# Decoder step on eight cores: two more weight-tile slots, a reordered start, the first FFN's down projection walked bank by bank, and casts of the mix tiles on ScalarE

## The chip, the cores and the metric

The kernel runs on all eight NeuronCores of one Trainium2 chip (cores 0 to 3 on one die, 4 to 7 on the other). Each core works alone on its share of the tokens. The metric is device time in microseconds of the slowest core, as the median of several executions; lower is better. On each core five engines follow their own instruction lists and meet only at semaphores: TensorE (PE, with its weight loads as PEld), VectorE (DVE), ScalarE (ACT), GpSimd (POOL) and SyncE (SP), which issues most of the DMAs.

## The reference

One layer of a hybrid decoder, cut to what matters here:

```python
def ffn_half(x, g, wg, wu, wd):
    return x + 0.5 * swiglu(rms_norm(x, g), wg, wu, wd)      # swiglu: (silu(h@wg) * (h@wu)) @ wd

x = ffn_half(x, g_ffn1, w1_gate, w1_up, w1_down)             # d_model 1024, d_ff 2816
u = rms_norm(x, g_mix)
qkv, z, qm, gates = split_proj(u, w_in)                      # one projection, 6400 columns
a_out = dilated window attention of q, k, v;  b_out = causal pooling of z
c_out = cross-attention of qm into rms_norm(mem) @ w_mem_kv  # 256 memory tokens
x = x + merge(a_out, b_out, c_out, gates, w_oa, w_ob, w_oc, w_out)
x = ffn_half(x, g_ffn2, w2_gate, w2_up, w2_down);  y = rms_norm(x, g_final)
```

Inputs and outputs are float32.

## The kernel before, in words

**Layout.** Features lie on the 128 partitions, tokens along the free dimension. A core computes the first FFN, k and v for T = 704 token slots (its own 130 and those it attends to), in two halves of 352 columns, one PSUM bank each; everything from q on is done for its own 130 slots. `KD` = 8 is the number of 128-feature blocks of the model, `FT` = 22 that of the FFN.

**Weights.** All weights come as one stream of 209 tiles of 128x1024 float32 (512 KB), loaded by SP in order into a ring of `RING` = 4 slots plus a few further slots that borrow dead memory later on. SP loads tile t when the tile before it in the slot is released. Tiles 0 to 43 are gate and up of the first FFN in turn, 44 to 65 its down projection, 66 to 69 mem_k, 70 to 73 mem_v, 74 to 79 k, 80 to 85 q, 86 to 91 v, and so on.

**Three matmuls for one.** Where 704 columns are computed, a float32 product is made of a rounded part (float32r) and two bfloat16 corrections. So each tile is split before use: ScalarE rounds it (`split_one` of ScalarE, L885), VectorE subtracts (L1081) and casts the rounded part to bfloat16 (L1083). Activations are split in the same way (`gained_low`, L1090 and L1091; `hid_low`, L1119 and L1120). One 128x128 weight block against one half is one matmul of `high` (L551) and two of `corrections` (L554, L555). Tiles of the own-token part (from q on) are used raw, in plain float32 (L811).

**First FFN.** Loop over f = 0 to 21: "pair f" is the gate tile and the up tile of 128 FFN features; each of the four outputs (gate or up, left or right half) gets 8 highs and 16 corrections in one bank, a *block* below. Pairs alternate between banks 0 to 3 and 4 to 7. VectorE scales both by `rstd`, ScalarE applies Silu, VectorE multiplies. For pair 0 the activations x * gain are split on the way in, half by half; the sum of squares is made by ScalarE (8 squares) and GpSimd (`sum_squares`, L1419, 7 adds), and `slot_stats` turns it into `rstd`, which the eviction of pair 0 needs, in the middle of pair 1. The down projection runs twice over the 22 FFN features e, once for each half of the 1024 outputs: per feature 8 highs over the eight banks, then 16 corrections.

**Mix.** From there a list of jobs: 4 mem_k (j = 0 to 3), 4 mem_v (4 to 7), 8 k (8 to 15), 6 q (16 to 21), 13 v (22 to 34), then z, qm, gates, merge and the second FFN. The list `FETCH_HIGH[j]` says up to which tile ScalarE has rounded when it comes to job j, `FETCH_LOW[j]` the same for VectorE; both follow from when the slots come free. In the four mem_k jobs ScalarE also makes `mix_high` (the rounded u) and the squares of blocks 4 to 7 of the new x, GpSimd sums them, VectorE splits u.

## Time and profile before

| | |
|---|---|
| median of 3 executions | 909.38 us (908.32 to 911.53) |
| profiled execution: its time | 912.0 us |
| profiled execution: span of the slowest core (core 7) | 910.0 us |
| spans of the eight cores | 898.2 to 910.0 us |
| PE busy on core 7 | 870.4 us, 96% |
| DVE / ACT / POOL busy | 440.6 / 220.3 / 72.2 us |

The span is the time from the first to the last instruction of a core; some 2 us of the execution's time lie outside it. An engine's busy time is summed over the span. In a timeline row the first number is the start in us from the start of the span, the second the length, then engine, source line, operation, what it writes and reads with shapes, how many instructions the row merges, and in square brackets how long the engine sat idle before and whose event ended that. Matmuls overlap, so the distance from start to start is what one costs.

### The profile page before, as it was taken

The numbers are of one execution on the slowest core, as the hardware profiler recorded it, in microseconds if no ns is written. First come the engines' busy times: TensorE is split into PE (matmuls) and PEld (weight loads), VectorE is DVE, ScalarE is ACT, GpSimd is POOL, SyncE is SP. The second block draws the span as 40 slices with busy tenths as digits, with TensorE's granted clock in tenths as the row PEclk, the third lists the DMA queues.
The fourth block names the chain that finished last, engine by engine and source line by source line (L and its number), as shares of the span: only waits on it lengthen the run. The fifth ranks groups of instructions, "written<-read, shape, count | busy, mean of one in ns | idle before, by whom it ended". The sixth has DMA issues, their size and how long they took to land.

```text
span 910.0 us, 14220 instructions; the slowest of 8 cores (898.2 to 910.0 us)
## 1 busy us (share of the span) xinstructions
PE 870.4 (96%) x6240; PEld 714.6 (79%) x6240; DVE 440.6 (48%) x692; ACT 220.3 (24%) x319; POOL 72.2 (8%) x104
## 2 busy tenths in 40 slices
PE   4799999999999998999999959989999999999997
PEld 3577777777777776777777757878798899999996
DVE  6865454444444446555777986554433324111112
ACT  6431212121212122333344452021111130300010
POOL 1500000000000000000020030015144100000000
PEclk9899999999999999999999988989989999999999
DMA  7122222222222221222232234357967679999870
GB/s 237 47 71 70 71 71 70 70 70 70 71 70 73 77 82 48 70 71 71 70 123 77 78 123 139 108 205 159 330 150 215 230 238 305 302 304 300 290 255 24
DMA packets 52589, 125.12 MB, mean 137 GB/s; under 512 B 4331, under 2 KB 25979, under 8 KB 52239
## 3 DMA queue, kind: packets, MB, share of 16 engines
q1 hardware_dynamic: 49584, 113.03, 38.6%
q0 software_dynamic: 2944, 11.19, 4.5%
q8 instruction: 49, 0.80, 0.4%
q14 instruction: 12, 0.10, 0.0%
HBM read 119.29 MB, written 4.91 MB: 136 GB/s over the span
## 4 chain that ended last, share of the span: by engine, by line
PE 91%; DVE 6%; DMA 2%; issue 1%; ACT 0%; SPq 0%; DVEq 0%; ACTq 0%
PE ps L551 20%; PE ps L554 18%; PE ps L555 18%; PE ps L811 15%; PE ps L839 4%; PE ps L786 2%; PE ps L825 2%; PE ps L788 2%; PE ps L789 2%; DVE u_half L1091 2%; PE ps L830 2%; DVE w_low_half L1081 1%; DMA x_full<-in_x 1%; PE ps L646 1%; PE ps L666 1%; DVE u_half L1090 1%
## 5 line engine op out<-in xcount | busy, mean ns | idle before, releaser
L554 PE MATMUL ps<-u_half,w_low_half 128*128 128x352 bf16 (+3 forms) x1136 | 341.9, 314 | 5.2 <-DVE u_half L1091 5.2
L555 PE MATMUL ps<-u_half,w_low_half 128*128 128x352 bf16 (+3 forms) x1136 | 340.2, 313 | 0.0
L551 PE MATMUL ps<-u,w_high 128*128 128x352 f32 (+3 forms) x1136 | 226.2, 341 | 14.3 <-DVE w_low_half L1083 10.6
L551 PEld LDWEIGHTS ps<-u,w_high 128*128 128x128 f32 x1136 | 186.1, 191 | 25.9 <-issue 15.1
L554 PEld LDWEIGHTS ps<-u_half,w_low_half 128*128 128x128 bf16 x1136 | 111.3, 98 | 74.8 <-DVE u_half L1091 6.2
L555 PEld LDWEIGHTS ps<-u_half,w_low_half 128*128 128x128 bf16 x1136 | 111.9, 98 | 50.3
L1081 DVE TENSOR_TENSOR w_low_half<-w_low_full,w_high 128x1024 bf16<-128x1024 f32 x87 | 110.4, 1269 | 62.2 <-ACT w_high L885 62.0
L885 ACT ACTIVATE w_high<-w_low_full 128x1024 fp32r<-128x1024 f32 x87 | 91.4, 1053 | 124.8 <-DMA w_low_full<-in_w_stream 124.4
L920 ACT ACTIVATE act_tmp<-act_tmp 128x704 f32<-128x704 f32 x22 | 17.4, 790 | 229.8 <-DVE act_tmp L1131 229.8
L811 PE MATMUL ps<-u_own,w_low_full 128*128 128x130 f32 x576 | 69.7, 280 | 0.0
L811 PEld LDWEIGHTS ps<-u_own,w_low_full 128*128 128x128 f32 x576 | 67.3, 194 | 2.1 <-issue 2.0
L1083 DVE CAST w_low_half<-w_high 128x1024 bf16<-128x1024 f32 x87 | 63.2, 727 | 3.0
L1131 DVE TENSOR_TENSOR act_tmp<-ps,rstd 128x704 f32<-128x704 f32 x22 | 19.6, 891 | 71.0 <-PE ps L555 70.9
L932 ACT ACTIVATE u<-hid_full 128x704 fp32r<-128x704 f32 x44 | 32.4, 783 | 66.1 <-PE ps L555 66.1
L1120 DVE TENSOR_TENSOR u_half<-hid_full,u 128x704 bf16<-128x704 f32 x44 | 40.4, 918 | 0.0
L1137 DVE TENSOR_TENSOR hid_full<-ps,rstd 128x704 f32<-128x704 f32 x22 | 19.5, 885 | 40.6 <-PE ps L555 40.6
L811 PE MATMUL ps<-u_own,hid_full 128*128 128x130 f32 x320 | 37.5, 275 | 0.0
L1119 DVE CAST u_half<-u 128x704 bf16<-128x704 f32 x44 | 23.0, 523 | 28.6 <-ACT u L932 28.6
L811 PEld LDWEIGHTS ps<-u_own,hid_full 128*128 128x128 f32 x320 | 36.6, 190 | 0.0
L1333 DVE COPY gates<-ps 128x130 f32<-128x130 f32 x24 | 7.0, 292 | 46.2 <-PE ps L811 46.2
L1429 POOL DMA_DIRECT2D hid_full<-in_mem x1 | 0.6, 557 | 330.3 <-DVE u_half L1120 330.3
L811 PE MATMUL ps<-u_own,u_full 128*128 128x130 f32 x208 | 25.6, 275 | 0.0
(250 smaller groups left out, 834.6 us busy)
## 6 DMA issues: line engine op xcount, KB each, us to landing
w_low_full<-in_w_stream SPq DMA_DIRECT2D x139, 512.0 KB, 3.6
hid_full<-in_w_stream SPq DMA_DIRECT2D x35, 512.0 KB, 5.6
u_full<-in_w_stream SPq DMA_DIRECT2D x19, 512.0 KB, 6.1
x_full<-in_w_stream SPq DMA_DIRECT2D x16, 512.0 KB, 5.0
x_full<-in_x SPq DMA_DIRECT2D x8, 352.0 KB, 11.3
out_k<-hid_full POOLq DMA_DIRECT2D x1, 1284.0 KB, 10.9
hid_full<-in_mem POOLq DMA_DIRECT2D x1, 1024.0 KB, 6.6
x_full<-bias_rows POOLq DMA_DIRECT2D x4, 256.0 KB, 6.8
```

What stands on the lines that cost most here:

```text
L551: pe.matmul(out, w[0], act[:, k, 0, cols], start=first, stop=False)
L554: pe.matmul(out, w[1], act16[:, k, 1, cols], start=False, stop=False)
L555: return pe.matmul(out, w[2], act16[:, k, 0, cols], start=False, stop=last)
L811: last = pe.matmul(own_out, own_weight(job.tiles[0], k), u_own[:, k, :], start=k == 0, stop=k == KD - 1)
L839: last = pe.matmul(own_out, own_weight(t, (FT * at[0] + f) % KD), h2[:, f, :], start=f == 0, stop=f == FT - 1)
L885: act.activation(tile_high[SLOT[t]], tile_raw[SLOT[t]], ACT.Copy).then_inc(w_split_high, 1)
L932: act.activation(u[:, 4 + e % 4, 0, :], hid_f[:, f, :], ACT.Copy).then_inc(hs_high, 1)
L1081: low = dve.tensor_tensor(tile_low[SLOT[t]], tile_raw[SLOT[t]], tile_high[SLOT[t]].bitcast(F32), ALU.subtract)
L1083: dve.tensor_copy(tile_high16[SLOT[t]], tile_high[SLOT[t]].bitcast(F32)).then_inc(w_split_low, 1)
L1119: dve.tensor_copy(u_pair16[:, 4 + e % 4, 1, :], u[:, 4 + e % 4, 0, :].bitcast(F32))
L1120: dve.tensor_tensor(u_pair16[:, 4 + e % 4, 0, :], hid_f[:, e % FT, :], u[:, 4 + e % 4, 0, :].bitcast(F32), ALU.subtract).then_inc(hs_low, 1)
L1131: dve.tensor_tensor(act_tmp[:, f % 2, :].rearrange("p (c t) -> p c t", c=2), ps[:, b:b + 2, 0:HALF], by_half, ALU.mult).then_inc(sem("gate ...
```

## The change

1. `RING` goes from 4 to 5 slots (`AHEAD` from 2 to 3 tiles), and a slot `G_SLOT` in the buffer of the gates is used for tiles from mem_k up to qm.
2. The start: x comes in eight pieces of all 704 columns (two issued by ScalarE), tiles 0 and 1 in halves, and pair 0 is computed block of features by block of features into four banks at once. 24 matmuls on constants (`WARM_UPS`) run ahead of it. GpSimd's constant loads wait for the last split activation.
3. Pairs 0 and 1 are copied raw out of PSUM by ScalarE (`keep_raw`) and scaled later; `slot_stats` moves from pair 1 to the middle of pair 2, the bias rows from pairs 2 to 6 to pairs 4 to 8.
4. Down takes the FFN features two at a time and goes bank by bank: per bank 2 highs and 4 corrections. The first two features are split into the buffer of the gates.
5. For tiles 66 and later that are split, ScalarE (`top_one`) casts the rounded part to bfloat16 after VectorE's subtraction, in place of VectorE.
6. Four of the eight adds for the second statistic move from GpSimd to VectorE.

The core of the diff:

```diff
-RING = 4
-AHEAD = 2
+RING = 5
+AHEAD = 3
+WARM_UPS = 24
...
+            for warm_up in range(WARM_UPS):
+                pe.matmul(ps[:, 7, 0:P], mean[:, :], mean[:, :], start=True, stop=True)
+            for k in range(KD):
+                for s in range(2):
+                    pe.wait_ge(first_high if k < KD // 2 else w_split_high, s + 1)
+                    if s == 0:
+                        pe.wait_ge(u_high, k + 1)
+                    for c in range(2):
+                        cols = slice(c * HALF, (c + 1) * HALF)
+                        high(ps[:, 2 * s + c, 0:HALF], weight(s, k), u, k, cols, k == 0)
+                for s in range(2):
+                    pe.wait_ge(first_low if k < KD // 2 else w_split_low, s + 1)
...
-                    if f == 1 and (c, s) == (1, 0):
+                    if f == 2 and (c, s) == (0, 1):
+                        pe.wait_ge(sem("gu_taken"), 2)
                         slot_stats(KD)
...
-                for f in range(FT):
-                    e, t = s * FT + f, T_DOWN1 + (s * FT + f) // 2
+                for n in range(FT // 2):
+                    t, first = T_DOWN1 + s * FT // 2 + n, s * FT + 2 * n
                     ready(t)
-                    pe.wait_ge(hs_low, e + 1)
+                    pe.wait_ge(hs_low, first + 2)
                     for b in range(8):
...
+                        for e in range(2):
+                            pe.matmul(out, weight(t, 4 * e + b // 2)[0], hid_parts(first + e)[0][:, cols],
+                                      start=n == 0 and e == 0, stop=False)
+                        for e in range(2):
+                            w, parts = weight(t, 4 * e + b // 2), hid_parts(first + e)[1]
+                            pe.matmul(out, w[1], parts[:, 1, cols], start=False, stop=False)
+                            last = pe.matmul(out, w[2], parts[:, 0, cols], start=False, stop=n == FT // 2 - 1 and e == 1)
...
+            def top_one(t):
+                if t >= T_MEMK:
+                    act.wait_ge(w_split_low, split_count(t))
+                    act.activation(tile_high16[SLOT[t]], tile_high[SLOT[t]].bitcast(F32), ACT.Copy).then_inc(w_top, 1)
...
                 low = dve.tensor_tensor(tile_low[SLOT[t]], tile_raw[SLOT[t]], tile_high[SLOT[t]].bitcast(F32), ALU.subtract)
+                if t >= T_MEMK:
+                    low.then_inc(w_split_low, 1)
+                    return
...
-                if f == FT - 1:
-                    hid_low(0)
+                if f >= FT - 2:
+                    hid_low(f - FT + 2)
...
+            gp.wait_ge(u_low, KD)
             gp.dma_start(rel1[0:N_BUCKETS, :], i["rel_bias"]).then_inc(sem("rel_in"), 16)
...
-            for d in range(KD):
+            for d in range(4):
                 sum_squares(KD + d, d, act_tmp[:, 0, :], act_tmp[:, d % 2, :])
```

**VectorE at the very start of the program, before.** The rows are line, operation, what it writes from what, shape. `u_half<-u` and `u_half<-x_full,gain,u` are the two halves of `gained_low`, `w_low_half` is a weight tile's split.

```order
L1098 MEMSET q_spread 128x40
L1090 CAST u_half<-u 128x352
L1091 SCALAR_TENSOR_TENSOR u_half<-x_full,gain,u 128x352
L1090 CAST u_half<-u 128x352
L1091 SCALAR_TENSOR_TENSOR u_half<-x_full,gain,u 128x352
L1081 TENSOR_TENSOR w_low_half<-w_low_full,w_high 128x1024
L1083 CAST w_low_half<-w_high 128x1024
```

**The same place now** (`gates_full` holds the bfloat16 tops of tiles 0 and 1):

```order
L1199 MEMSET q_spread 128x40
L1183 TENSOR_TENSOR w_low_half<-w_low_full,w_high 128x512
L1185 CAST gates_full<-w_high 128x512
L1191 CAST u_half<-u 128x704
L1192 SCALAR_TENSOR_TENSOR u_half<-x_full,gain,u 128x704
L1183 TENSOR_TENSOR w_low_half<-w_low_full,w_high 128x512
L1185 CAST gates_full<-w_high 128x512
L1191 CAST u_half<-u 128x704
L1192 SCALAR_TENSOR_TENSOR u_half<-x_full,gain,u 128x704
```

Sixteen splits of 352 columns became eight of 704, and the two whole tile splits became four halves, the first of which stands ahead of all activations.

**ScalarE around the first mem_k jobs, before.** `w_high<-w_low_full` rounds a tile, L946 is `mix_high`, L938 the square, L968 and L969 the roots of the memory statistic.

```order
L885 ACTIVATE w_high<-w_low_full 128x1024 x2
L968 ACT_TABLE_LOAD
L968 ACTIVATE gates<-ps,eps 128x256
L969 ACTIVATE small<-ps,eps 128x4
L885 ACTIVATE w_high<-w_low_full 128x1024
L946 ACTIVATE u<-x_full,gain 128x704
L938 ACTIVATE act_tmp<-x_full 128x704
L885 ACTIVATE w_high<-w_low_full 128x1024
L946 ACTIVATE u<-x_full,gain 128x704
```

**The same place now** (L943 rounds a tile, L948 is the added cast, L1036 and L1028 `mix_high` and the square):

```order
L943 ACTIVATE w_high<-w_low_full 128x1024 x2
L948 ACTIVATE gates_half<-gates 128x1024
L948 ACTIVATE w_low_half<-w_high 128x1024 x3
L1056 ACT_TABLE_LOAD
L1056 ACTIVATE gates_full<-ps,eps 128x256
L1057 ACTIVATE small<-ps,eps 128x4
L943 ACTIVATE w_high<-w_low_full 128x1024 x2
L1036 ACTIVATE u<-x_full,gain 128x704
L1028 ACTIVATE act_tmp<-x_full 128x704
L948 ACTIVATE w_low_half<-w_high 128x1024 x2
```

Four casts now stand ahead of the memory roots, and two more behind the first square. Further on, at the first k job, ScalarE's list was and is this, from the last roundings ahead of the second statistic's roots (`rstd<-ps,eps`); before:

```order
L885 ACTIVATE x<-x_full 128x1024
L885 ACTIVATE w_high<-w_low_full 128x1024
L891 ACTIVATE rstd<-ps,eps 128x352 x2
L1029 ACTIVATE small<-ps,eps 128x20
L1030 ACTIVATE small<-ps,eps 2x2
L885 ACTIVATE w_high<-w_low_full 128x1024 x7
```

and now:

```order
L943 ACTIVATE x<-x_full 128x1024
L943 ACTIVATE w_high<-w_low_full 128x1024 x3
L954 ACTIVATE rstd<-ps,eps 128x352 x2
L1119 ACTIVATE small<-ps,eps 128x20
L1120 ACTIVATE small<-ps,eps 2x2
L943 ACTIVATE gates<-gates_full 128x1024
L948 ACTIVATE x_half<-x 128x1024
L948 ACTIVATE w_low_half<-w_high 128x1024 x3
```

The roots now stand behind two more roundings, and the first cast of a k tile (tile 75, `x_half<-x`) behind five roundings and the roots.

## Rows read from the trace of the kernel before

**Rows 1.** The page, first line.

```profile
span 910.0 us, 14220 instructions; the slowest of 8 cores (898.2 to 910.0 us)
```

**Rows 2.** Waits of PE on core 7: us in total, times, longest.

```profile
PE ps L786 <- DVE w_low_half L1083: 13.3, 3, 9.1
PE ps L551 <- DVE w_low_half L1083: 10.6, 2, 10.4
```

**Rows 3.** Timeline of the start on core 7; the last row begins pair 1.

```profile
10.37 0.93 PE L551 MATMUL ps<-u,w_high 128*128 128x352 f32 x2 [10.37 <-DVE w_low_half L1083]
...
24.50 11.85 POOL L1419 TENSOR_TENSOR ssum<-ssum,hid_full 128x704 f32<-128x704 f32 x6
...
32.12 2.69 DVE L1081 TENSOR_TENSOR w_low_half<-w_low_full,w_high 128x1024 bf16<-128x1024 f32 x1
...
37.43 1.56 PE L551 MATMUL ps<-u,w_high 128*128 128x352 f32 x8
```

**Rows 4.** Timeline of VectorE at the end of the down projection, back to back.

```profile
513.67 0.52 DVE L1090 CAST u_half<-u 128x704 bf16<-128x704 f32 x1
514.10 0.94 DVE L1091 SCALAR_TENSOR_TENSOR u_half<-x_full,gain,u 128x704 bf16<-128x704 f32 x1
514.97 1.22 DVE L1081 TENSOR_TENSOR w_low_half<-w_low_full,w_high 128x1024 bf16<-128x1024 f32 x1
516.22 0.69 DVE L1083 CAST w_low_half<-w_high 128x1024 bf16<-128x1024 f32 x1
```

**Rows 5.** Stretches of the start: engines, PEclk, DMA share, last GB/s.

```profile
0.00:10.00 10.00, 0.00 (x0) 0.00 (x0) 3.62 (x10) 3.61 (x5) 2.63 (x8) 1.00 0.76 189
10.00:20.00 10.00, 8.30 (x29) 4.98 (x30) 7.90 (x19) 7.37 (x14) 0.00 (x0) 1.00 0.98 319
```

**Rows 6.** Timeline of PE: two blocks of pair 21, and a down block's first weight load.

```profile
345.69 1.57 PE L551 MATMUL ps<-u,w_high 128*128 128x352 f32 x8
349.37 1.55 PE L551 MATMUL ps<-u,w_high 128*128 128x352 f32 x8
...
516.42 0.19 PEld L551 LDWEIGHTS ps<-u,w_high 128*128 128x128 f32 x1
```

**Rows 7.** Timeline from pair 21 to the down projection.

```profile
354.69 0.89 DVE L1120 TENSOR_TENSOR u_half<-hid_full,u 128x704 bf16<-128x704 f32 x1
355.68 2.43 PE L551 MATMUL ps<-u,w_high 128*128 128x352 f32 x8 [2.35 <-issue]
360.92 1.57 PE L551 MATMUL ps<-u,w_high 128*128 128x352 f32 x8
```

**Rows 8.** One of those microseconds, PE alone: busy, granted clock, DMA.

```profile
356.00:357.00 1.00, 1.00 (x5) 0.50 0.05 16
```

**Rows 9.** Timeline of PE in the mix: mem_k 1, 2; k 1; q 0; v 0, 1.

```profile
523.76 1.20 PE L551 MATMUL ps<-hid,w_high 128*128 128x256 f32 x8
526.49 1.19 PE L551 MATMUL ps<-hid,w_high 128*128 128x256 f32 x8
565.21 1.71 PE L551 MATMUL ps<-u,x 128*128 128x384 f32 x8
588.79 1.95 PE L811 MATMUL ps<-u_own,x_full 128*128 128x130 f32 x16
603.01 1.40 PE L786 MATMUL ps<-w_high,u 128*128 128x256 f32 x5 [3.31 <-DVE w_low_half L1083]
608.14 1.38 PE L786 MATMUL ps<-w_high,u 128*128 128x256 f32 x8
```

**Rows 10.** Timeline of ScalarE and SP in the mix.

```profile
527.26 1.06 ACT L885 ACTIVATE w_high<-w_low_full 128x1024 fp32r<-128x1024 f32 x1 [0.30 <-DMA w_low_full<-in_w_stream]
528.23 0.87 ACT L946 ACTIVATE u<-x_full,gain 128x704 fp32r<-128x704 f32 x1
...
555.39 0.33 SPq L520 DMA_DIRECT2D x_full<-in_w_stream  x1
560.27 1.06 ACT L885 ACTIVATE x<-x_full 128x1024 fp32r<-128x1024 f32 x1 [5.41 <-DMA x_full<-in_w_stream]
```

More of the change, by code:

```diff
@@ L450, in decoder_step @@
         w_in = [sem(f"w_in{n}") for n in range(len(SLOT_FROM))]
+        w_top = sem("w_top")
+        first_in = [sem(f"first_in{t}") for t in range(2)]
+        first_high, first_low = sem("first_high"), sem("first_low")
         w_split_high, w_split_low = sem("w_split_high"), sem("w_split_low")
@@ L927, in hid_high @@
                     act.wait_ge(hid_made, f + 1)
-                if e < 4:
+                if 2 <= e < 6:
                     act.wait_ge(up_done, FT)
-                else:
+                elif e >= 6:
                     act.wait_ge(w_used, (e - 4) // 2 + 1)
-                act.activation(u[:, 4 + e % 4, 0, :], hid_f[:, f, :], ACT.Copy).then_inc(hs_high, 1)
+                act.activation(hid_parts(e)[0], hid_f[:, f, :], ACT.Copy).then_inc(hs_high, 1)
+            for f in range(FT):
+                splits.until(2 * f + AHEAD)
+                if f >= FT - 2:
+                    hid_high(f - FT + 2)
+                act.wait_ge(sem("gate_scaled"), f + 1)
+                act.activation(act_tmp[:, f % 2, :], act_tmp[:, f % 2, :], ACT.Silu).then_inc(silu_done, 1)
+                splits.until(2 * f + 1 + AHEAD)
             def square(d):
@@ L969, in mem_roots @@
                 act.activation(mem_col, ps[:, 5, 0:4], ACT.Sqrt, bias=eps[:, :]).then_inc(sem("mem_rooted"), 1)
-            splits.until(T_MEMK + 2)
+            splits.until(T_MEMK + 3)
+            tops.until(T_MEMK + 3)
             mem_roots()
@@ L1085, in _, with first_split @@
             splits = Splits(split_one)
+            def first_split(part, t):
+                at = slice(part * TILE // 2, (part + 1) * TILE // 2)
+                dve.wait_ge((first_high, w_split_high)[part], t + 1)
+                low = dve.tensor_tensor(tile_low[t][:, at], tile_raw[t][:, at], tile_high[t][:, at].bitcast(F32), ALU.subtract)
+                order.then_wait(low)
+                dve.tensor_copy(first_top[:, t, at], tile_high[t][:, at].bitcast(F32)
+                                ).then_inc((first_low, w_split_low)[part], 1)
             def gained_low(which, high, k, cols):
@@ L1100, in _ @@
             dve.wait_ge(sem("gain_in"), 16)
-            for c in range(2):
-                for k in range(KD):
-                    gained_low(0, KD * c + k + 1, k, slice(c * HALF, (c + 1) * HALF))
-                    if c == 0 and k in (1, KD - 1):
-                        splits.until(0 if k == 1 else 1)
-            splits.until(AHEAD + 1)
+            splits.n = 2
+            for k in range(KD):
+                if k == 0:
+                    first_split(0, 0)
+                gained_low(0, k + 1, k, slice(0, T))
+                if k == 0:
+                    first_split(0, 1)
+                if k in (2, 3):
+                    first_split(1, k - 2)
+            splits.until(7)
             dve.wait_ge(sem("rooted"), 2)
@@ L1370, in _ @@
                     d = 4 + j // 2
[L1371 removed]
+                    dve.wait_ge(sem("squared"), KD + d + 1)
+                    dve.wait_ge(sem("x_summed"), KD + d)
+                    dve.tensor_tensor(ssum[:, :], ssum[:, :], act_tmp[:, d % 2, :], ALU.add).then_inc(sem("x_summed"), 1)
+                    gained_low(1, KD + d + 1, d, slice(0, T))
                 for h in range(HG):
```

184 lines of the change are left out of this document (115 added, 69 removed).

## The prediction

> **What bounds the kernel now.** I read the page first, then PE's waits, then the timeline around each wait. The span of the slowest core is 910.0 us [rows 1] and PE is busy in nearly all of it, so only the places where PE stands still or runs at the lower clock can give time back; everything else matters only through them. PE's waits name two groups: 13.3 us in the mix, always for VectorE's cast of a weight tile, and 10.6 us for the first tile [rows 2]. The timelines place them. At the start PE issues its first matmul at 10.37 us and begins pair 1 only at 37.43 us [rows 3]. At full speed a block costs 3.68 us from start to start [rows 6], so pair 0, four blocks, is 14.7 us of work inside 37.4 us. From pair 21 to the down projection PE stands still for 2.35 us, and the next eight highs and sixteen corrections then take 5.24 us in place of 3.68 [rows 7], because the granted clock has fallen to 0.50, the 1.2 GHz level [rows 8]. In the mix, q 0 starts 65.0 us after the second mem_k job, and v 0 starts after another 3.31 us of waiting and takes 5.13 us [rows 9], where a job of the same number of matmuls on the same number of columns takes 2.73 [rows 9]. So a stall costs its length and about 1.5 to 2.4 us of low clock after it.
>
> **The start (edits 1 to 3).** The prices of VectorE: the split of one 704-column block costs 1.30 us (two ops, start to start), a tile's subtraction 1.25 us and its cast 0.69 [rows 4]. Alone, the eight blocks are 10.4 us and four half tiles (half of 1.94 each) 3.9 us, 14.3 us together. Before, the last of them were not alone: while GpSimd made its adds, 11.85 us for six, the subtraction of a tile took 2.69 us [rows 3]. Now GpSimd's list begins with a wait for the last split, so its adds come behind all fourteen microseconds. When can VectorE begin? The core moved 1.9 MB in the first 10 us and then 0.319 MB per us [rows 5]. All of x and tiles 0 and 1 are 3.95 MB, so the last block of x lands near 16.5 us; the first half tile and the first block (0.6 MB, at the head of two queues) I put at 6 us, ScalarE's rounding of the half tile at 6.5. VectorE then ends at 6.5 + 14.3 = 20.8 us, a little behind the data. PE has 12 matmuls per block of features, 1.84 us; it begins in earnest when VectorE's first pieces exist, near 8.7, and ends pair 0 at about 23.5. The 24 matmuls of the warm-up run before that and are hidden by the wait for data. At 0.11 us per pass of a plain float32 matmul of this width (16 passes of q in 1.95 us) [rows 9] and two passes each they cost 5.3 us at the full clock and 10.6 at half; at half they would end near 12 and push pair 0's end to 26.5.
>
> What is late next is tile 2. ScalarE rounds it after five squares (some 0.8 us each, the nearest row being 0.87 for a 704-column op [rows 10]): last x at 16.5, its rounding 17.3, squares 21.3, tile 2 at 22.3. VectorE subtracts and casts by 24.3, or by 26 if a GpSimd add (about 2 us) falls between, as it did before. So pair 1 starts between 24 and 26; I take 26, and 0.5 us for a clock that dips in the gaps: 26.5 against 37.43, **10.9 us saved**. Best bound 24 (13.4 saved). Worst bound 31.2 (6.2 saved): all the adds fall on tiles 2 and 3, or PE runs half of pair 0 at 1.2 GHz. The statistic is asked for 2.5 pairs later than the data of pair 1, at about 26.5 + 14.7 + 7.4 = 48 us; GpSimd's adds, begun near 23, are through by 37. The raw copies of pairs 0 and 1 (four of about 0.8 us on ScalarE) lie beside 29 us of matmuls; without that cover they would cost 3.2.
>
> **FFN to down (edit 4).** Before, PE waited there for VectorE's split of a feature, whose subtraction starts at 354.69 and lasts 0.89 us [rows 7]. After the change the first step wants features 0 and 1, and feature 1's split stands in VectorE's list where feature 0's stood, directly behind the scaling of the last up output. So the wait ends at the same place, and the 2.35 us and the 1.6 us of low clock stay: **nothing**, bounds 1 us either way. The order 2 highs and 4 corrections per bank holds the same matmuls. It adds 132 changes from corrections to highs (176 groups of highs in place of 44). A weight load of a high takes 0.19 us, and the 24 matmuls of a block are 0.153 us apart on average (3.68 / 24) [rows 6]; if each added change showed the difference, the loss is 132 x 0.04 = 5.3 us. If highs standing in twos hid their loads better by as little as 0.01 us each, 352 of them would gain 4 us. The 3.68 us of a block already hold one such change, so I take 0.
>
> **The mix (edits 1, 5, 6).** Count from the start of mem_k 1 [rows 9]. PE would reach mem_v 2 (tiles 72, 73) at 3 x 2.73 + 2 x 2.75 = 13.7 us, plus a short wait for tile 71, say 14.4. Before, that tile's cast came late because VectorE did everything; its longest wait was 9.1 us [rows 2]. Now ScalarE carries the casts. Ahead of mem_v 2 its list holds, behind the memory roots (free at about 3.0: VectorE's subtraction of tile 69, then the cast, a table load and two roots), five roundings (70 to 74), four of mix_high with a square, and four casts (70 to 73). A rounding is 0.97 us from start to start, mix_high 0.87 [rows 10]; the added cast has no row, and I price it as the rounding, the same engine and size (bounds: 0.69 as on VectorE, 1.06). That is 4.9 + 6.6 + 3.9 = 15.4, so tile 73 is ready at 18.3 us: a wait of 3.9 us, plus some 2 us of low clock. mem_v 2 ends near 23. Next the statistic waits for VectorE's add (moved from GpSimd, some 0.9 us, with the job's eviction 1.4). Tile 75 can be loaded only after VectorE's last split, 2.7 us behind mem_v 2, at 25.7, and lands 4.9 us later [rows 10], at 30.6. Then comes the queue that the change makes: the first k cast stands on ScalarE behind roundings 76, 77, 78 and 79 and the roots. Three tiles at 1.5 us behind one another, a rounding, the roots 1.3, one more rounding and the cast itself give 39.3 us for k 1. Before, k 1 began 41.45 us after mem_k 1 [rows 9]. So 2.2 us nearer, less about 1 us for the clock after this stall: **1.2 us saved**, bounds 5 saved (the first stall shrinks to nothing) and 3 lost (both stalls keep the clock low).
>
> The Trainium skill (ScalarE: Activation LUTs, Rules for kernel authors) advises VectorE over ScalarE for plain elementwise work; by it edit 5 is a loss, and this trace agrees as to the price of one op. By the rule alone, the eight casts of tiles 66 to 73 at 0.28 us more would make this term a loss of 2.2 us.
>
> **v 0.** Tile 86 now goes to the added slot, which is released at the end of the k jobs; before, a tile of q had to be finished first. With 4.9 us for landing, 1 for rounding, 1.25 and 1 behind it, tile 87 is ready about 10.5 us after q 0 starts. The six q jobs last 10.9 us (588.79 to 603.01 less 3.31) [rows 9]. The stall goes, and with it 5.13 - 2.73 of low clock: **5.7 us saved**; bounds 2 and 5.7.
>
> **Sum.** 10.9 + 0 + 1.2 + 5.7 = 17.8 us. The profiled execution took 912.0 us, so 894.2; it lay 2.6 us over the median of the runs shown, and from the median, 909.4, the same sum gives 891.6. I say **891.5**, 886 to 897 for this case alone.
>
> **Rivals.**
> *ScalarE becomes the bound of the mix.* For it: ScalarE's list ahead of mem_v 2 is longer than PE's work. Against it: VectorE's delay before was 9.1 us. The term turns into 3 lost: 896.
> *The start keeps its wait, on tile 2 in place of the splits.* For it: VectorE's ops lengthen to 2.69 us beside an add [rows 3]. Against it: the wait at the head of GpSimd's list. Pair 1 at 31.2: 896.
> *Slower: the weight loads of highs are exposed.* Place: each of the 132 added changes. If a high's load had to wait for the correction ahead of it to finish, a change would cost about 0.2 us, 26 us in all, and the kernel would take 918. It decides from 17.8 / 132 = 0.13 us per change. Against it: every block has one such change and still goes at 0.153 us per matmul, less than one exposed load [rows 6]. The Trainium skill (TensorE: Matmul & The Clock Gate, Part 3, The mechanism) says that a weight load overlaps a running matmul only in another row group or through the background buffer; without that buffer this rival would hold, and the blocks here speak for the buffer.
> *No gain: the weight stream sets the end.* The time saved early would be lost waiting for tiles in the second FFN: 909. PE shows no wait for a DMA of a tile there.
>
> **How the numbers follow.** Chances: forecast 0.68, ScalarE 0.12, tile 2 0.12, exposed loads 0.04, no gain 0.04. The best bounds together (13.4 + 4 + 5 + 5.7) give 881, the worst short of the slower rival (6.2 - 5.3 - 3 + 2) about 909; the two rivals at 896 and one bad bound beside them reach 901. Range 881 to 901. A difference of 0.3%, 2.7 us, is about what can be told from no change: faster 0.92, same 0.04, slower 0.04.
>
> **What would show it.** Pair 1 starts at 24 to 28 us; the gap before down stays 2 to 2.6 us; a down step of two features takes 7.4 us; PE waits in mem_v 2 and at k 1 for ScalarE's L948 instead of VectorE; v 0 has no wait. It is wrong if pair 1 starts after 30, if a down step is not 7.4, or if the waits for L948 exceed 10 us together.

## The result and the profile after

The changed kernel takes 898.26 us in the median against 909.56 us; the ratio, taken over undisturbed executions alone, is 0.9868, 95% interval 0.9849 to 0.9886. It is faster by 1.3%, inside the predicted range (881 to 901), and 6.8 us slower than the predicted 891.5.

First line and three rows of the page of after (a digit is the busy share of 1/40 of the span in tenths; PEclk the granted clock):

```profile
span 896.0 us, 14314 instructions; the slowest of 8 cores (886.2 to 896.0 us)
...
PE   8999999999999998999999978999999999999996
...
ACT  6522121212121213333335564063111221200010
...
PEclk9999999999999999999999986999989999999999
```

One hole is left, from 515 to 560 us (a slice is 22.4 us): PE 7, 8 and clock 8, 6. That is the mix, and ScalarE has its list for it in the same two slices (6, 4). PE's waits on core 4, the slowest, name the rest (us in total, times, longest):

```profile
PE ps L584 <- ACT x_half L948: 4.2, 1, 4.2
PE ps L844 <- ACT w_low_half L948: 3.7, 2, 3.1
PE ps L666 <- issue: 2.3, 1, 2.3
PE ps L605 <- DVE ssum L1486: 1.5, 1, 1.5
```

Where PE waited for VectorE's casts in the mix before, 13.3 us [rows 2], it now waits for ScalarE's (L948 is `top_one`), 7.9 us. Timeline of core 4 from the start to the first down groups:

```profile
1.21 8.35 PE L611 MATMUL ps<-mean 128*128 128x128 f32 x48 [1.21 <-DVE rel L1198]
...
25.99 1.57 PE L584 MATMUL ps<-u,w_high 128*128 128x352 f32 x8
...
344.11 0.56 PE L666 MATMUL ps<-gates,w_high 128*128 128x352 f32 x2 [2.27 <-issue]
345.11 1.01 PE L666 MATMUL ps<-gates,w_high 128*128 128x352 f32 x2
346.89 1.01 PE L666 MATMUL ps<-gates,w_high 128*128 128x352 f32 x2
...
349.42 0.61 PE L666 MATMUL ps<-gates,w_high 128*128 128x352 f32 x2
350.35 0.60 PE L666 MATMUL ps<-gates,w_high 128*128 128x352 f32 x2
```

The second row begins pair 1, at 25.99 us against 37.43 [rows 3]. The gap ahead of down (2.27 us) has stayed [rows 7]; groups of 2 highs and 4 corrections are 0.93 us apart at full speed, 7.44 for a step of two features, and 1.78 apart (345.11 to 346.89) at the low clock. Now the mix on core 4 (mem_k 1, mem_v 2, two rows of the statistic, k 1, v 0, v 3):

```profile
513.01 1.20 PE L584 MATMUL ps<-hid,w_high 128*128 128x256 f32 x8
...
529.97 1.19 PE L844 MATMUL ps<-gates,hid 128*128 128x256 f32 x4 [3.13 <-ACT w_low_half L948]
...
536.92 1.42 PE L605 MATMUL ps<-ssum,mean 128*128 128x352 f32 x4 [1.47 <-DVE ssum L1486]
538.18 3.23 PE L690 MATMUL ps<-mean,ssum 128*128 128x2 f32 x22
...
554.91 2.90 PE L584 MATMUL ps<-u,x 128*128 128x384 f32 x8 [4.25 <-ACT x_half L948]
...
591.82 0.71 PE L844 MATMUL ps<-gates,u 128*128 128x256 f32 x4 [0.59 <-ACT w_low_half L948]
...
599.96 0.70 PE L844 MATMUL ps<-gates,u 128*2 128x256 f32 x4
```

k 1 begins 41.90 us after mem_k 1, before 41.45 [rows 9]: the mix has gained nothing up to there. Over the eight cores it begins 36.5 to 41.9 us after mem_k 1, 39.2 in the mean; before, 38.5 to 41.5 and 39.4 in the mean. v 0 waits 0.59 us in place of 3.31 (0 to 1.0 over the cores, before 2.7 to 3.6). What keeps k 1 stands in ScalarE's and SP's timeline of core 4:

```profile
512.50 1.06 ACT L948 ACTIVATE w_low_half<-w_high 128x1024 bf16<-128x1024 f32 x1 [6.13 <-DVE w_low_half L1171]
...
528.78 1.99 ACT L948 ACTIVATE w_low_half<-w_high 128x1024 bf16<-128x1024 f32 x2
...
538.10 0.33 SPq L557 DMA_DIRECT2D x_full<-in_w_stream  x1
...
545.40 1.06 ACT L943 ACTIVATE x<-x_full 128x1024 fp32r<-128x1024 f32 x1 [14.63 <-DMA x_full<-in_w_stream]
...
552.76 1.06 ACT L943 ACTIVATE gates<-gates_full 128x1024 fp32r<-128x1024 f32 x1 [0.41 <-DMA gates_full<-in_w_stream]
553.73 1.04 ACT L948 ACTIVATE x_half<-x 128x1024 bf16<-128x1024 f32 x1
```

ScalarE stands idle 6.13 us, then works without a break from 512.50 to 530.77, and mem_v 2 waits for the last cast but one of that stretch, tile 73's; then it is idle 14.63 us until tile 75 lands. VectorE subtracts tile 75 from 547.07 to 548.3, but its cast comes only at 553.73, behind the roundings of 76 to 79 and the roots.

How much low clock a stall costs differs by core. Two stretches of core 4 behind the 3.13 us stall (span, PE busy, granted clock, DMA), and the three that follow the stall on core 6, which is the same 3.13 us:

```profile
530.00:534.00 4.00, 4.00 (x19) 0.50 0.00 0
534.00:538.00 4.00, 2.53 (x11) 0.75 0.00 0
```

```profile
528.00:532.00 4.00, 2.95 (x24) 1.00 0.00 0
532.00:536.00 4.00, 3.50 (x25) 1.00 0.47 156
536.00:540.00 4.00, 4.00 (x23) 0.59 0.97 380
```

Core 4 fell to 1.2 GHz at once; core 6 kept 2.4 GHz until 536 us and then stood at 0.59 for 4 us. Over the eight cores k 0 begins 29.3 to 33.4 us after mem_k 1, with the same wait in front on each.

The starts on all cores, averaged, show where the time went:

| mean of 8 cores (slowest core), us | before | after | difference | predicted |
|---|---|---|---|---|
| start of mem_k 1 | 521.30 (523.76) | 513.36 (513.01) | -7.9 (-10.8) | -10.9 |
| mem_k 1 to v 3 | 86.4 (90.0) | 83.6 (86.95) | -2.8 (-3.0) | -6.9 |
| v 3 to the end | 295.6 (296.2) | 294.2 (296.0) | -1.4 (-0.2) | 0 |

On single cores the last part takes 293.0 to 296.2 us with either kernel; no run here shows why, so its 1.4 us are not counted as a gain of the change.

### The profile page after: what moved, and what is told of

The parts are those of the page before. It is cut to its first block, busy times and chain, and to the rows that moved or that the text cites. A ratio compares the mean times of both kernels' runs of the same rounds, so it can differ in the third digit from the quotient of the medians.

```text
span 896.0 us, 14314 instructions; the slowest of 8 cores (886.2 to 896.0 us)
## 1 busy us (share of the span) xinstructions
PE 875.3 (98%) x6288; PEld 712.1 (79%) x6288; DVE 420.8 (47%) x660; ACT 243.9 (27%) x341; POOL 67.7 (8%) x100
## 4 chain that ended last, share of the span: by engine, by line
PE 91%; DVE 4%; ACT 2%; DMA 2%; issue 1%; SPq 0%; DVEq 0%; ACTq 0%
PE ps L869 15%; PE ps L584 14%; PE ps L591 13%; PE ps L592 13%; PE ps L666 6%; PE ps L670 6%; PE ps L671 5%; PE ps L897 4%; PE ps L883 2%; PE ps L844 2%; PE ps L846 2%; PE ps L847 2%; PE ps L888 2%; DMA w_low_full<-in_w_stream 1%; PE ps L704 1%; PE ps L724 1%
## 5 line engine op out<-in xcount | busy, mean ns | idle before, releaser
L591 PE MATMUL ps<-u_half,w_low_half 128*128 128x352 bf16 (+4 forms) x768 | 230.6, 313 | 0.9 <-DVE u_half L1192 0.7
L592 PE MATMUL ps<-u_half,w_low_half 128*128 128x352 bf16 (+5 forms) x736 | 219.9, 312 | 0.0
L584 PE MATMUL ps<-u,w_high 128*128 128x352 f32 (+4 forms) x768 | 150.7, 337 | 0.1
L591 PEld LDWEIGHTS ps<-u_half,w_low_half 128*128 128x128 bf16 x768 | 75.0, 98 | 48.1 <-issue 1.9
L670 PE MATMUL ps<-u_half,w_low_half 128*128 128x352 bf16 x336 | 104.4, 318 | 0.0
L671 PE MATMUL ps<-u_half,w_low_half 128*128 128x352 bf16 x336 | 102.6, 313 | 0.0
L666 PE MATMUL ps<-u,w_high 128*128 128x352 f32 x336 | 101.2, 382 | 0.0
L943 ACT ACTIVATE w_high<-w_low_full 128x1024 fp32r<-128x1024 f32 x81 | 84.7, 1051 | 59.0 <-DMA w_low_full<-in_w_stream 59.0
L592 PEld LDWEIGHTS ps<-u_half,w_low_half 128*128 128x128 bf16 x736 | 72.2, 98 | 32.6
L869 PE MATMUL ps<-u_own,w_low_full 128*128 128x130 f32 x656 | 80.5, 281 | 0.0
L869 PEld LDWEIGHTS ps<-u_own,w_low_full 128*128 128x128 f32 x656 | 77.5, 195 | 2.5 <-issue 2.5
L670 PEld LDWEIGHTS ps<-u_half,w_low_half 128*128 128x128 bf16 x336 | 32.5, 97 | 29.7
L1176 DVE CAST w_low_half<-w_high 128x1024 bf16<-128x1024 f32 x64 | 48.6, 759 | 2.2
L671 PEld LDWEIGHTS ps<-u_half,w_low_half 128*128 128x128 bf16 x336 | 33.3, 99 | 8.6
```

Of the source, the lines that this page charges most:

```text
L584: pe.matmul(out, w[0], act[:, k, 0, cols], start=first, stop=False)
L591: pe.matmul(out, w[1], act16[:, k, 1, cols], start=False, stop=False)
L592: return pe.matmul(out, w[2], act16[:, k, 0, cols], start=False, stop=last)
L666: pe.matmul(out, weight(t, 4 * e + b // 2)[0], hid_parts(first + e)[0][:, cols], start=n == 0 and e == 0, stop=False)
L670: pe.matmul(out, w[1], parts[:, 1, cols], start=False, stop=False)
L671: last = pe.matmul(out, w[2], parts[:, 0, cols], start=False, stop=n == FT // 2 - 1 and e == 1)
```

## The experiments

Each was run beside the kernel before; its ratio is to that kernel, and its edit is shown against the changed kernel. Against the changed kernel (0.9868) a difference of 0.001 is 0.9 us, and one between two such ratios is uncertain by about 0.003, 2.6 us, at most 2.9 (half widths of 0.0019 and up to 0.0026, squared and added). Smaller differences are read from the traces alone, of which there is one for each kernel.

**e1: the k casts first.** ScalarE, at the last mem_v job:

```diff
+                if j == LAST_MEM:
+                    splits.until(76)
+                    tops.until(75)
+                    splits.until(77)
+                    tops.until(76)
                 splits.until(FETCH_HIGH[j])
```

> Question: what keeps k 1 waiting 4.25 us for ScalarE's L948 in the changed kernel? Edit: at the last mem_v job ScalarE casts tiles 75 and 76 as soon as their subtractions exist, instead of behind the roundings of 77, 78, 79 and the three roots. Theory A (ScalarE's own order is the cause): tile 75 lands at 545.4, VectorE subtracts it by 548.3, so its cast is there at about 549.4, before k 0 ends at 550.7; k 1 starts without a wait near +37.6 us behind mem_k 1 (now +41.9), and the low clock behind the wait goes too: k 1 took about 5.9 us where a k job of its size takes 3.7, so 4 to 7 us of the kernel, ratio to the kernel before near 0.981 where the changed kernel has 0.987. Theory B (the late landing of tile 75, which waits for VectorE's last split, is the cause): the wait only changes its name to VectorE or the transfer, 0 to 1.5 us saved, ratio 0.985 to 0.987. The first wait for L948, in mem_v 2 (3.1 us), stays by both.

Measured: 0.9795 (0.9769 to 0.9821), 6.6 us faster than the changed kernel. k 0 and k 1 on core 6, the slowest, where k 1 still waits 1.00 us for ScalarE's cast (on core 5 0.12 us, on the others not at all):

```profile
544.80 1.64 PE L584 MATMUL ps<-u,w_high 128*128 128x384 f32 x8
550.06 1.65 PE L584 MATMUL ps<-u,x 128*128 128x384 f32 x8 [1.00 <-ACT x_half L948]
```

The eight highs of k 1 take 1.65 us, not 2.90: the clock no longer falls. Theory A holds: k 1 begins 34.0 us after mem_k 1 in the mean in place of 39.2, although tile 75 lands hardly sooner (29.5 us after mem_k 1 in the mean, with the changed kernel 29.9).

**e2: casts on VectorE.** `top_one` and PE's wait for it are gone, and VectorE casts every tile:

```diff
...
-                if t >= T_MEMK:
-                    low.then_inc(w_split_low, 1)
-                    return
                 order.then_wait(low)
```

> Question: what is edit 5 (casts of the mix tiles on ScalarE) worth by itself? Edit: VectorE casts all tiles again, ScalarE none; everything else stays changed, the added slot and the four adds on VectorE among it. Theory of the prediction: the casts on ScalarE shortened the wait in the mix; with VectorE's list longer by eight casts of 0.69 us (5.5 us) ahead of mem_v 2, whose last subtraction now ends at 529.6, that job starts some 4 to 5 us later than now (a wait of 7 to 8 us in place of 3.1), and k 1, whose tile is cast directly behind its subtraction, waits no more: -4.3 us there and up to -2.5 of low clock. Sum between 2 us slower and 2 us faster than the changed kernel, ratio 0.985 to 0.989. v 0 keeps its missing wait, since the added slot is what frees it. Rival: the casts on ScalarE are what took away v 0's wait; then v 0 waits about 3 us again and the kernel is 4 to 6 us slower than the changed one, ratio near 0.992.

Measured: 0.9820 (0.9798 to 0.9841), 4.4 us faster than the changed kernel, where the theory allowed 2 at most: it missed. PE's waits on core 0, the slowest:

```profile
PE ps L603 <- DVE ssum L1479: 3.3, 1, 3.3
PE ps L842 <- DVE w_low_half L1169: 2.7, 1, 2.7
```

mem_v 2 waits 2.7 us, not 7 to 8: VectorE's list for tile 73 was not lengthened by as much, since it had its own idle time (4.0 us ahead of 516.5 in the changed kernel) to fill. The statistic waits longer, 3.3 us in place of 1.5 on six cores. k 1 and v 0 wait for nothing. So edit 5, as it was ordered, costs 4.4 us (uncertain by 2.6), and v 0 does not owe its freedom to it.

**e3: first down step by features.** Only for s = 0, n = 0:

```diff
+                    if s == 0 and n == 0:
+                        for e in range(2):
+                            pe.wait_ge(hs_low, e + 1)
+                            for b in range(8):
...
+                                pe.matmul(ps[:, b, 0:HALF], weight(t, 4 * e + b // 2)[0],
...
+                            for b in range(8):
...
+                        last.then_inc(w_used, 1)
+                        continue
                     pe.wait_ge(hs_low, first + 2)
```

> Question: is the gap ahead of the down projection (2.3 us, and slow groups behind it) nothing but the wait for feature 1's split? Edit: only the first step of the first half goes by features, feature 0's eight highs and sixteen corrections first; it needs feature 0's split alone, which VectorE made a whole pair earlier. Theory A: the highs of feature 0 start right behind pair 21 (gap under 0.3 us), 3.7 us of work cover feature 1's split, the granted clock does not fall: 2.3 + 1.6 = 3.9 us faster than the changed kernel, ratio near 0.983. Theory B: banks 4 to 7 of that step still hold pair 21's outputs until VectorE has scaled them, so the wait moves to the fifth or seventh high of feature 0 and about 1 to 2 us and the fall of the clock stay: 1 to 2 us faster, ratio 0.985 to 0.986.

Measured: 0.9839 (0.9816 to 0.9861), 2.6 us faster by the ratios. The end of pair 21 and the first step, core 7:

```profile
341.10 1.55 PE L584 MATMUL ps<-u,w_high 128*128 128x352 f32 x8
...
344.78 1.85 PE L664 MATMUL ps<-gates,w_high 128*128 128x352 f32 x8
...
348.75 1.57 PE L664 MATMUL ps<-gates,w_high 128*128 128x352 f32 x8
```

344.78 is 3.68 us behind the last block of pair 21: the gap is gone, and feature 0's 24 matmuls take 3.97 us where before they took 5.24 behind a gap of 2.35 [rows 7], 3.6 us together. The 0.3 us left is within the eight highs (1.85 us).

**e4: down by features.** All 22 steps with eight highs and sixteen corrections per feature, the waits of the changed kernel:

```diff
-                for n in range(FT // 2):
-                    t, first = T_DOWN1 + s * FT // 2 + n, s * FT + 2 * n
+                for f in range(FT):
+                    e, t = s * FT + f, T_DOWN1 + (s * FT + f) // 2
...
+                    for b in range(8):
...
+                        pe.matmul(ps[:, b, 0:HALF], weight(t, f % 2 * 4 + b // 2)[0],
+                                  hid_parts(e)[0][:, b % 2 * HALF:(b % 2 + 1) * HALF], start=f == 0, stop=False)
+                    for b in range(8):
```

> Question: what does the order of two highs and four corrections per bank cost or give, all else equal? Edit: the down projection goes feature by feature again, eight highs and sixteen corrections, with the operands and the waits of the changed kernel (the first matmul of a step still wants both features). Prediction's term: 0, ratio 0.987. By the steps of the two traces, 7.44 us for two features now against 7.37 before, 22 steps: 1.5 us faster; against it the gap of 0.7 us between the two halves of the down projection, which only the order by features showed, comes back. Sum 0.8 us faster than the changed kernel, ratio 0.986. If exposed weight loads of the added changes were worth 0.04 us each, 5 us faster, ratio 0.981.

Measured: 0.9868 (0.9847 to 0.9889): no difference in the times, as predicted. The traces show the 0.8 us expected: mem_k 1 begins 485.7 us after pair 1 in the mean of the cores, with the changed kernel 486.6.

**e5: no wait at the head of GpSimd's list.**

```diff
-            gp.wait_ge(u_low, KD)
```

> Question: does the wait at the head of GpSimd's list keep the start short? Edit: that wait (for the last split of x) is taken out; GpSimd issues its four loads at once and makes its adds as soon as ScalarE's squares exist. Theory of the prediction: GpSimd's adds lengthen VectorE's ops beside them (in the changed kernel's trace a subtraction of a tile takes 3.27 us beside an add and 1.22 alone, a cast 2.06 and 0.69 to 0.76), so the split of tile 2 ends later and pair 1 starts near 28 to 31 us in place of 26.0; its four loads also go ahead of tiles in the queues. 2 to 5 us slower than the changed kernel, ratio 0.989 to 0.992. Rival: the squares come so late (the fifth behind the last block of x) that at most one add meets tile 2, and pair 1 starts within 1 us of 26: ratio 0.987 to 0.988.

Measured: 0.9905 (0.9888 to 0.9923), 3.4 us slower than the changed kernel. Pair 1 starts at 29.65 to 33.04 us over the cores (mean 31.0; changed kernel 25.6 to 28.0, mean 26.8). Core 6, GpSimd, VectorE and PE:

```profile
23.30 2.38 POOL L1535 TENSOR_TENSOR ssum<-hid_full 128x704 f32<-128x704 f32 x1 [19.60 <-ACT hid_full L983]
...
24.03 2.39 DVE L1192 SCALAR_TENSOR_TENSOR u_half<-x_full,gain,u 128x704 bf16<-128x704 f32 x1
26.35 2.71 DVE L1171 TENSOR_TENSOR w_low_half<-w_low_full,w_high 128x1024 bf16<-128x1024 f32 x1
...
31.20 2.70 PE L584 MATMUL ps<-u,w_high 128*128 128x352 f32 x8 [3.07 <-DVE w_low_half L1176]
```

Beside an add VectorE's split takes 2.39 us in place of 0.95, a tile's subtraction 2.71 in place of 1.22, pair 1 waits 2.2 to 3.2 us for tile 2's cast on every core (with the changed kernel only on core 0, 2.0 us), and its first highs then run at the low clock (0.54 from 31 to 34 us on core 6). That is the larger part of the 4.3 us by which pair 1 starts later, and it is the prediction's reason for the wait. The edit does a second thing: GpSimd's four loads are issued from 1.3 us on, ScalarE rounds the last block of x at 20.2 us in the mean in place of 18.2, and VectorE's last split of x begins 1.3 us later. No run takes the two apart. The Trainium skill (SBUF — State Buffer, Who interferes with whom) says that a VectorE instruction with two SBUF inputs contends with a GpSimd instruction that reads SBUF, for a port pair that only one of them holds at a time; the trace agrees: 2.39 us against 0.95.

**e6: no warm-up.**

```diff
-WARM_UPS = 24
+WARM_UPS = 0
```

> Question: do the 24 matmuls of the warm-up give anything, or are they only hidden? Edit: none of them. Theory A (hidden and without effect): pair 0 goes at the pace of the data, pair 1 starts at 26 as before, ratio 0.987. Theory B (they lift the clock before the data is there): without them the granted clock is at half of 2.4 GHz when pair 0 begins, and the first blocks of features take up to twice 1.85 us until it rises; the data's pace (VectorE's 14 us) covers a part of that, pair 1 starts 0.5 to 3 us later, ratio 0.988 to 0.990.

Measured: 0.9867 (0.9848 to 0.9886): no difference. The first highs of pair 0 on core 6:

```profile
10.41 1.51 PE L584 MATMUL ps<-u,w_high 128*128 128x352 f32 x4 [10.41 <-ACT u L977]
...
14.28 1.60 PE L584 MATMUL ps<-u,w_high 128*128 128x352 f32 x4
```

Four highs take 1.51 and 1.60 us in place of 0.93, so PE begins more slowly without the warm-up, although the profile's clock reads 1.00 in these stretches. Pair 1 starts at 26.1 to 28.4 us, mean 27.2 against 26.8: PE has caught up with VectorE, whose last split of x ends at 23.6 us in the mean here and at 23.4 with the changed kernel.

**e7: no added slot in the mix.** `G_SLOT` and its tile views are left out:

```diff
...
-SLOT_UNTIL = (NT,) * G_SLOT + (T_QM,)
+SLOT_UNTIL = (NT,) * G_SLOT
...
```

> Question: is the slot that holds a tile only during the mix what took v 0's wait away (5.7 us in the prediction's sum)? Edit: that slot is left out; the ring of five and the casts on ScalarE stay. Theory A (the slot is the cause): tile 86 again waits for a finished tile of q, v 0 waits about 3 us and then runs at the low clock, 4 to 6 us slower than the changed kernel, ratio 0.991 to 0.993. The start of the mix also loses: tile 66 has to wait for a ring slot, so some tiles ahead of mem_v 2 come later. Theory B (the ring of five with casts on ScalarE frees VectorE, and the slot is not needed there): v 0 starts without a wait, ratio 0.986 to 0.988.

Measured: 0.9898 (0.9878 to 0.9918), 2.7 us slower than the changed kernel (uncertain by 2.6), between the two theories. PE's longest waits on core 0:

```profile
PE ps L580 <- ACT x_half L944: 3.8, 1, 3.8
PE ps L840 <- ACT w_low_half L944: 3.3, 1, 3.3
PE ps L840 <- ACT x_half L944: 3.3, 1, 3.3
```

The third is v 0's wait, back at 3.3 us, 1.4 to 3.3 over the cores (before 2.7 to 3.6). The second now comes a job earlier, 11.7 us after mem_k 1. The wait is as theory A has it: the slot is the cause of v 0's gain, at about half the 5.7 us it was given.

**e8: all orders mended.** e1 and e3 together (not shown again), and around the jobs up to mem_v 3:

```diff
...
             tops.until(T_MEMK + 3)
+            splits.until(T_MEMK + 4)
+            table_for(ACT.Sqrt)
             mem_roots()
...
                     mix_high(4 + j)
+                    if j == 3:
+                        tops.until(FETCH_LOW[j])
                     square(4 + j)
...
+            splits.until(T_MEMK + 3)
             add_down(1)
-            splits.until(T_MEMK + 3)
...
-                splits.until(FETCH_LOW[j])
+                splits.until(76 if j == LAST_MEM else FETCH_LOW[j])
...
-                if j < LAST_MEM and j % 2 == 0:
-                    d = 4 + j // 2
+                if j in (0, 2, 3, 4):
+                    d = 4 + (0, 2, 3, 4).index(j)
```

> All four stalls of PE that the changed kernel still shows between pair 21 and k 1 attacked by order alone. Edits: first down step by features (as e3); casts of tiles 75 and 76 ahead of later roundings (as e1), with VectorE's subtractions of both ahead of the eviction of the last mem_v job; ScalarE rounds tile 70 and loads the root's table ahead of the memory roots, and casts tile 73 ahead of the last square; VectorE subtracts tile 69 ahead of the adds of the second half, and makes the adds and splits of features 6 and 7 one and two jobs earlier. Theory (the stalls are queues, not work: ScalarE is busy 18 us without a break ahead of mem_v 2 but stood idle 6.1 us just before): mem_v 2's wait falls from 3.1 to under 1 us, the statistic's 1.5 to under 0.3, k 1's to 0; with e1's 6.6 us and e3's 2.7 to 3.6 and the low clock that follows the 3.1 us stall (0 to 4 us by core) the kernel takes 880 to 886 us, ratio 0.968 to 0.974. Rival (work is the bound: ScalarE plus VectorE have no slack ahead of mem_v 2): the wait only moves, the ratio is the sum of e1 and e3, 0.976 to 0.978.

Measured: 882.43 us (881.97 to 883.06), 0.9692 (0.9675 to 0.9709), 16 us faster than the changed kernel and the fastest version of this study. mem_k 1, mem_v 2, the statistic and k 1 on core 0:

```profile
512.83 1.20 PE L584 MATMUL ps<-hid,w_high 128*128 128x256 f32 x8
...
526.93 0.71 PE L858 MATMUL ps<-gates,hid 128*128 128x256 f32 x4 [0.28 <-ACT w_low_half L962]
...
530.47 1.42 PE L605 MATMUL ps<-ssum,mean 128*128 128x352 f32 x4 [0.59 <-DVE ssum L1509]
...
543.17 1.63 PE L584 MATMUL ps<-u,x 128*128 128x384 f32 x8 [0.50 <-ACT x_half L962]
```

The 3.13, 1.47 and 4.25 us that core 4 of the changed kernel shows are 0.28, 0.59 and 0.50 here. Over the eight cores mem_v 2 waits 0 to 0.4 us, the statistic 0.6 (0.3 was expected at most), and k 1 nothing on five cores and 0.5, 1.5 and 2.2 on cores 0, 2 and 7. k 1 begins 29.9 us after mem_k 1 in the mean in place of 39.2, with one instruction more (one that makes ScalarE load the root's table early), all on the same engines. The waits were queues, not work.

**e9: the four adds back on GpSimd** (edit 6 undone).

```diff
...
-                    dve.tensor_tensor(ssum[:, :], ssum[:, :], act_tmp[:, d % 2, :], ALU.add).then_inc(sem("x_summed"), 1)
...
-            for d in range(4):
+            for d in range(KD):
                 sum_squares(KD + d, d, act_tmp[:, 0, :], act_tmp[:, d % 2, :])
...
```

> Question: what are the four adds worth that edit 6 moves from GpSimd to VectorE? Edit: they go back to GpSimd; all else stays changed. Theory A (they only sit on VectorE and delay nothing that PE waits for, except the statistic): VectorE's list ahead of mem_v 2 is 2.6 us shorter, but ScalarE's casts set that wait, so it stays 3.1 us; the statistic's wait of 1.5 us (VectorE's last add stands behind an eviction) changes to GpSimd's add, about 2 us long, which starts as soon as the square exists: it is done before mem_v 2 ends, and the 1.5 us go. Between 0 and 2 us faster than the changed kernel, ratio 0.985 to 0.987. Theory B (an add on GpSimd lengthens VectorE's ops beside it, as at the start, where a subtraction takes 2.7 us beside one and 1.2 alone): four adds stretch VectorE's subtractions by up to 1.5 us each, ScalarE waits for them, mem_v 2 comes 2 to 6 us later: ratio 0.989 to 0.994.

Measured: 0.9856 (0.9836 to 0.9876), not to be told from the changed kernel. Both theories show in the trace: the statistic waits for nothing, and mem_v 2 waits 4.1 us in place of 3.1. GpSimd and VectorE on core 6:

```profile
524.94 4.57 POOL L1533 TENSOR_TENSOR ssum<-ssum,act_tmp 128x704 f32<-128x704 f32 x2 [1.61 <-ACT act_tmp L1028]
...
527.90 2.36 DVE L1192 SCALAR_TENSOR_TENSOR u_half<-x_full,gain,u 128x704 bf16<-128x704 f32 x1
```

1.5 us are gained and 1.0 lost: edit 6 is worth nothing by itself that these times can tell.

**e10: e8 with the casts on VectorE** (the edits of e2 and e8, without ScalarE's order for 75 and 76).

```diff
...
-            splits.until(T_MEMK + 3)
-            tops.until(T_MEMK + 3)
+            splits.until(T_MEMK + 4)
+            table_for(ACT.Sqrt)
             mem_roots()
...
```

> Question: which engine should make the casts once the orders are mended? Edit: e8 with the casts of the mix tiles on VectorE. Theory A (the sharing between two engines is right, only its queue was wrong): VectorE, which has no break from 516 to 540 us when it casts, again bounds mem_v 2 and the statistic, 2.7 and 1.7 to 3.3 us of wait as in e2, and the low clock behind them: 3 to 8 us slower than e8's 882.4, ratio 0.972 to 0.978. Theory B (the cast is cheaper on VectorE, 0.69 against 1.0 us, and the order did all): within 1 us of e8, ratio 0.968 to 0.970.

Measured: 0.9757 (0.9734 to 0.9780), 0.0065 above e8, 5.9 us (uncertain by 2.6). On every core the statistic waits 2.5 us for VectorE and mem_v 2 0.9 us, where 2.7 was expected. A part is not the mix: mem_k 0 waits 1.3 us for VectorE's adds, because the split of tile 69 that was put ahead of them is a cast longer here. From mem_k 1 to v 3 the eight cores take 76.1 us in the mean, with e8 72.4: 3.7 us. Theory A, with both its waits. But e8's order was made for casts on ScalarE: an order made for VectorE, or the four adds on GpSimd beside it, was not tried, so the 3.7 us are not the price of the engine alone.

**e11: the mix's orders alone** (e8 without e3's edit; shown against e8).

```diff
-                    if s == 0 and n == 0:
-                        for e in range(2):
-                            pe.wait_ge(hs_low, e + 1)
...
                     pe.wait_ge(hs_low, first + 2)
```

> Question: do the parts of e8 add up? Edit: e8 without the first down step by features, so the mix's orders alone. If they add: e8's 0.9692 and e3's gain of 2.7 us (by its ratio) to 3.6 us (by its trace) give 0.972 to 0.973, about 885 to 886 us. If e3's gain is only visible where the mix is mended (because a core that gains there waits in the mix for the same transfer): 0.969 to 0.971.

Measured: 0.9735 (0.9715 to 0.9755), 3.9 us above e8. The parts add, within the 2.6 us: e3's step is worth about the 3.6 us that its trace showed.

## Why the prediction was partly right, step by step

**Start.** The time is right, pair 1 at 25.99 us against the 26.5 worked out; the step that should set it is not. VectorE on core 4, the first half tile, the last split of x and tile 2's cast:

```profile
8.39 0.69 DVE L1183 TENSOR_TENSOR w_low_half<-w_low_full,w_high 128x512 bf16<-128x512 f32 x1 [7.07 <-ACT w_high L964]
...
22.17 0.94 DVE L1192 SCALAR_TENSOR_TENSOR u_half<-x_full,gain,u 128x704 bf16<-128x704 f32 x1
...
24.48 0.76 DVE L1176 CAST w_low_half<-w_high 128x1024 bf16<-128x1024 f32 x1
```

VectorE began at 8.39 us, not 6.5, and then worked without a break as forecast, so it was through at 23.1 in place of 20.8, and pair 0 lasted until 25.99 in place of 23.5. Pair 1 followed it without a gap, here and on six other cores. Tile 2, which the sum put last at 26, was ready at 25.2; only core 0 waited for it. That the two times nearly met is luck. Holding GpSimd back does keep tile 2 early (e5). The 48 passes of the warm-up took 8.35 us, between the two prices given (by the row of q, 0.12 us for a pass, these are 5.9 and 11.7), and were hidden (e6). What failed for the total is the sum's reference. "The profiled execution took 912.0 us, so 894.2; it lay 2.6 us over the median of the runs shown, and from the median, 909.4, the same sum gives 891.6": 10.9 us was the gain of core 7, whose pair 1 had begun at 37.43 us where the mean of the eight cores before was 34.6 (31.2 to 39.1), and it was then taken off the median. The mean of the eight cores gained 7.9 us up to mem_k 1. Of the 6.8 us missed, 3.0 lie there; the mix with v 0, below, is 4.1 by the same means.

**Down.** "Nothing" for the gap is right: 2.27 us against 2.35, for the reason given (e3: with feature 0 alone wanted, it is gone). 0 for the order is right within what the times can tell (e4): a step of two features became 0.07 us longer (7.44 us against 7.37), six added changes of 0.012 us each, against the 0.2 us of the slower rival. The Trainium skill (TensorE: Matmul & The Clock Gate, Part 3, The mechanism) allows a weight load to overlap a running matmul through the background buffer; the trace agrees, since an exposed 0.19 us load at each added change would have made the step 1.1 us longer.

**Mix.** This step missed, on the profiled cores by its sign: "1.2 us saved" for k 1 and the clock behind it. From the slowest core to the slowest, k 1 came 0.45 us later behind mem_k 1, and from k 1 to q 0 another 1.8 us were lost (25.4 us against 23.6): 2.3 us lost. Two things were wrong. The first is the reference again: the 39.3 us worked out for k 1 is what the eight cores show in the mean (39.2), but the mean of before was 39.4, not core 7's 41.45, so about 0.2 us and not 2.2 were there to save. The second is "less about 1 us for the clock": after the same stall the cores came to k 0 up to 4 us apart, and k 1's highs on core 4 took 2.90 us in place of 1.65. That 39.3 agrees is partly luck, for of its pieces mem_v 2's wait (3.9 worked out, 3.13 measured) was too long, and tile 75's landing (4.9 us after its issue) too short: it took 5.0 to 7.7 us over the cores, with three more tiles issued right behind it. e1 shows that the landing did not set k 1; the casts' place in ScalarE's list did. The prediction saw that queue (roundings and roots ahead of the cast) and priced its length, but a sum against before cannot show what the casts alone do, since the slot and the adds changed with them. Against a kernel that differs in the casts alone, edit 5 loses 4.4 us (e2). What happened comes nearest to the rival "ScalarE becomes the bound of the mix", 0.12 and 896 us, whose term is 3 lost.

The Trainium skill (ScalarE: Activation LUTs, Rules for kernel authors) puts plain elementwise work such as add and mul on VectorE, not on ScalarE. As the casts were ordered e2 bears the rule out. With the queue mended e10 against e8 goes the other way, by 3.7 us in the mix: the cast is dearer on ScalarE (1.04 us against 0.69), but in e10 VectorE works without a break from 505 to 533.7 us (core 4). An order made for VectorE might still do better.

**v 0.** The wait went, 3.31 to 0.59 us, by the added slot (e7); four cores have none left, the others up to 1.0 us. From q 0 to v 3, core 4 gained 5.3 us of the 5.7 predicted on core 7; taken alone the slot is worth about 2.7 us, and without it v 0 waits 1.4 to 3.3 us. The four times named for tile 87 (4.9, 1, 1.25 and 1) add up to 8.2 us, not to 10.5; either lies within the 10.9 us of the q jobs, so the term does not hang on it.

What part of the mean's 2.8 us the ring of five has by itself was not tried.

## What to carry to other kernels

When work moves to an engine that is less busy, write down its list in order around the transfer that everyone waits for, and ask of each new instruction what it stands behind: here the same casts on ScalarE were 4.4 us slower than on VectorE while those of the k tiles stood behind roundings and roots, and some 4 to 6 us faster once both engines' lists had been put in an order made for them. A sum from one profiled core is set against that core's execution; for the median, average the term over all the cores first. A stall of 3 us on the engine that sets the end costs itself and a clock that may fall behind it, so a wait too short to look worth mending may be worth twice its length: mending waits of 11 us in all on the slowest core (2.3, 3.1, 1.5 and 4.2) gave 16 (e8).

## What the runs showed of the hardware that was not expected

- The same 3.13 us stall of PE was followed, in the next 4 us, by a granted clock of 0.50 on core 4 and 1.00 on core 6 of one execution; over the cores k 0 began up to 4 us apart behind it.
- On core 4 the clock stood at 0.50 from 530 to 534 us although PE was busy in all of it, and 22 matmuls of two columns took 3.23 us at 538.18.
- Without a warm-up four highs took 1.51 to 1.60 us in place of 0.93, while the profile's clock read 1.00, and it made no difference to the end, since VectorE set the pace.
- Four loads issued by GpSimd in the first microseconds (e5) went with the last block of x being rounded 2.0 us later in the mean.
